# An attention layer on eight cores: the rows of its feature tiles dealt out over the partitions in another order

## The chip, the cores and the metric

The kernel runs on one Trainium2 chip as one program on 8 cores. Each core has TensorE (PE in the profile; PEld is its weight load), VectorE (DVE), ScalarE (ACT), GpSimd (POOL) and SyncE (SP), and moves data between memory (HBM) and its 128 partitions of SBUF by DMA; matmul results are summed in PSUM. The metric is device time of the slowest core, in microseconds (us). Before the change it is 850.88 us, the median of 3 runs (849.53 to 851.86).

## The reference, cut to what matters

One layer (DEPTH is 1) over 256 tokens with 4096 features, all in float32: an RMS norm, one input projection to queries, keys, values and a gate, windowed attention, an output projection added to the input, and a gated embedding added at the end.

```python
h = rms_norm(x, norm_g[i])                       # 256 x 4096
u = h @ w_in                                     # 4096 x (4096 + 1024 + 1024 + 4096)
q, k, v, z = jnp.split(u, [Q_W, Q_W + KV_W, Q_W + 2 * KV_W], axis=-1)
q = rms_norm(q per head, q_g); k = rms_norm(k per head, k_g)
s = q . k * ATTN_SCALE - slopes * |t - s|, masked beyond 128; softmax with a sink column
x = x + (o * silu(z)) @ w_out                    # 4096 x 4096
gate = sigmoid(rms_norm(x, ple_norm_g) @ w_gate) # 4096 x 4096
x = x + (p @ w_proj) * gate
```

A product over the features sums 4096 terms; in which order the features are taken does not change what is computed.

## The kernel before, in words

Four groups of 64 tokens and two halves of the output columns make 8 cores: core c has tokens of group c // 2 and half c % 2. Each core computes keys and values for all 256 tokens, so each core reads nearly all weights itself, in float32. The features are cut into 32 tiles (KT) of 128 rows; a row of a tile is one feature and goes to one partition.

The whole program is one list of *units* (lines 89 to 119). A unit is one load of weights into a ring in SBUF and the matmuls that use it:

- Four *phases* of the input projection, two key/value groups with their queries and gates each: per feature tile a unit "a" (128 x 1024, 512 KB, from w_a) and a unit "b" (128 x 1536, 768 KB, from w_b). That is 128 units of each kind. In phase 0 each tile's tokens (128 x 256, from xT, 128 KB) are loaded ahead of it too.
- The output projection: 128 units "out" of 512 KB. Then the gate: 60 units of 512 KB and 8 of 256 KB, with 4 units "proj".

Each unit goes through the same line of engines. SP issues its DMA into the ring raw_w (line 327), as soon as the ring has room: it waits on lo_done, a count that VectorE raises. ScalarE copies the tile to w_hi in a rounded type (line 420), VectorE computes the rest w_lo = raw - w_hi (line 587), and TensorE multiplies with both (lines 770, 771, and 780 to 782 for keys and values). The ring raw_w holds 11264 columns of 4 bytes in each partition; the ring of w_hi and w_lo holds 5120. SP's order is the order of the list, and every engine walks the same list. The attention of phase p is worked in small pieces between the units of phase p + 1.

The token tile in partition order is used in four places: ScalarE and VectorE scale it with the column of g1 (norm weights, loaded at line 528) into aT, which the input matmuls hold; GpSimd sums its squares and keeps the core's own 64 tokens in xo (line 348); and in the output projection add_x (lines 787 to 794) multiplies xo with an identity matrix, 32 matmuls of 128 columns, so that the input x is added to the sum in PSUM.

Before the change, partition q of a tile holds the tile's row q. A load is one DMA whose source is 128 consecutive rows in HBM (4 KB each in "a", 6 KB in "b", 1 KB in xT).

Of the kernel before, what the change touches and what calls it, by code (L numbers as in the profile page):

```python
# [24 lines left out]
P = 128  # L25
# [27 lines left out]

RAW_COLS, W_COLS = 11264, 5120
X_RING = 8
ATT_A, ATT_B = 6, 7
PROJ_AT = 20
LAST_SMALL = 8
# [87 lines left out]
def encoder_layer(nc, xT, w_a, w_b, w_out, w_gate, w_proj, pT, g1T, g2T, q_gT, k_gT, sink, key_pos, own_pos, out):  # L146
    ctx = ExitStack()
    with ctx:
        def sb(name, shape, dt=F32):
            return ctx.enter_context(nc.sbuf_tensor(name, shape, dt))  # L150

        def sem(name):
            return ctx.enter_context(nc.semaphore(name))
# [16 lines left out]
        xo = sb("xo", [P, KT, OWN])  # L170
# [27 lines left out]
        def x_st(kt):  # L198

            slot = kt % X_RING  # L200
            return S[:, slot, :] if slot < 4 else kvs[:, (slot - 4) // 2, (slot % 2) * SEQ:(slot % 2 + 1) * SEQ]

        dist = sb("dist", [P, SEQ])
        ident, ones = sb("ident", [P, P]), sb("ones", [P, 1])
        g1, g2 = sb("g1", [P, KT]), sb("g2", [P, KT])
# [13 lines left out]
        ps = ctx.enter_context(nc.psum_tensor("ps", [P, 8, N], F32))  # L219
# [3 lines left out]
        hi_done, lo_done, unit_done = sem("hi_done"), sem("lo_done"), sem("unit_done")  # L223
        x_in = [sem(f"x_in{k}") for k in range(X_RING)]
        x_hi, x_lo, x_squared, x_kept = sem("x_hi"), sem("x_lo"), sem("x_squared"), sem("x_kept")
        own_squares, sums_ps, ms_ready, r_ready = sem("own_squares"), sem("sums_ps"), sem("ms_ready"), sem("r_ready")
        g1_in, vec_in, pos_in, p_in = sem("g1_in"), sem("vec_in"), sem("pos_in"), sem("p_in")
# [23 lines left out]
        def raw(u):  # L251
            return raw_w[:, RAW_AT[u]:RAW_AT[u] + UNITS[u].cols]
# [10 lines left out]
        TOP, BOTTOM = slice(0, OWN), slice(OWN, P)  # L263
# [15 lines left out]
        def gate_part_of(u):  # L279
            for part in range(2):  # L280
                i = u - FIRST["gate", part + 1]
                if 0 <= i < 12:
                    return part, i
            return None, None
# [8 lines left out]

        @block.sync
        def _(sp):
            def source(unit):
                if unit.kind == "a":
                    return w_a[unit.part, unit.kt]
                if unit.kind == "b":
                    return w_b[unit.part, unit.kt]  # L300
                if unit.kind == "out":
                    return w_out[unit.part, unit.kt, unit.sub]
                if unit.kind == "proj":
                    return w_proj[unit.sub, unit.kt]
                if unit.part == 0:
                    return w_gate[unit.kt]
                block_of = w_gate[KT + (unit.part - 1) * KT // 2 + unit.kt // 2]
                return block_of[:, unit.kt % 2 * N:unit.kt % 2 * N + unit.cols]

            def store(piece):  # L310
                n = PIECE_NO[piece]
                _, lo, hi, col = piece
                sp.wait_ge(g_out, n + 1)
                sp.dma_start(out[:, col:col + hi - lo], gs[:, col:col + hi - lo]).then_inc(stored, 16)

            for u, unit in enumerate(UNITS):
                if unit.kind == "a" and unit.part == 0:
                    kt = unit.kt
                    if kt >= X_RING:

                        sp.wait_ge(x_lo, kt - X_RING + 1)
                        sp.wait_ge(x_squared, kt - X_RING + 1)
                        sp.wait_ge(x_kept, kt - X_RING + 1)
                    sp.dma_start(x_st(kt), xT[kt]).then_inc(x_in[kt % X_RING], 16)
                if RAW_AFTER[u] > 0:
                    sp.wait_ge(lo_done, RAW_AFTER[u])
                sp.dma_start(raw(u), source(unit)).then_inc(raw_in[u % RAW_SEMS], 16)
                if u == FIRST["gate", 1] + STORE_AFTER:
                    for piece in PIECES[0]:
                        store(piece)  # L330
            for piece in PIECES[1] + PIECES[2]:
                store(piece)
            sp.wait_ge(stored, 16 * len(PIECE_NO))
# [3 lines left out]
        def _(pool):  # L337
# [66 lines left out]
            for piece in PIECES[0] + PIECES[1]:  # L404
                n = PIECE_NO[piece]
                _, lo, hi, col = piece
                part = gs[:, col:col + hi - lo]
                pool.wait_ge(g_sig, n + 1)
                pool.tensor_tensor(part, part, pj[:, col:col + hi - lo], ALU.mult).then_inc(g_mul, 1)
                pool.wait_ge(g_mul, n + 1)  # L410
                pool.tensor_tensor(part, part, x1[:, col:col + hi - lo], ALU.add).then_inc(g_out, 1)
# [3 lines left out]
        def _(act):  # L415
# [104 lines left out]
            def gate_sigmoid(piece):  # L520
                n = PIECE_NO[piece]
                _, lo, hi_, col = piece
                act.wait_ge(r1_ready, 1)
                act.wait_ge(g_sum, n + 1)
                part = gs[:, col:col + hi_ - lo]
                nc.scalar.activation(part, part, ACT.Sigmoid, scale=r1).then_inc(g_sig, 1)

            act.dma_start(g1[:, :], g1T).then_inc(g1_in, 16)
            act.wait_ge(g1_in, 16)

            def small_load(n):
# [15 lines left out]
            for u, unit in enumerate(UNITS):  # L547
# [14 lines left out]
                b = u - FIRST["proj", 0] - 6  # L562
# [4 lines left out]
                part, i = gate_part_of(u)  # L567
# [16 lines left out]
        def _(dve):  # L584
# [167 lines left out]
            for piece in PIECES[2]:  # L752
                n = PIECE_NO[piece]
                _, lo_, hi_, col = piece
                part = gs[:, col:col + hi_ - lo_]
                if n == PIECE_NO[PIECES[2][0]]:
                    dve.wait_ge(g_out, n)
                dve.wait_ge(g_sig, n + 1)
                nc.vector.tensor_tensor(part, part, pj[:, col:col + hi_ - lo_], ALU.mult).then_inc(g_mul, 1)

                dve.wait_ge(g_out, n)
                dve.wait_ge(g_mul, n + 1)
                nc.vector.tensor_tensor(part, part, x1[:, col:col + hi_ - lo_], ALU.add).then_inc(g_out, 1)
# [3 lines left out]
        def _(pe):  # L767
# [19 lines left out]
            def add_x(part, sub):  # L787

                pe.wait_ge(x_kept, KT)
                pe.wait_ge(consts, 3)  # L790
                for b in range(2 * sub, 2 * sub + 2):
                    for k in range(N // P):
                        nc.tensor.matmul(ps[TOP, 4 * part + b, k * P:(k + 1) * P], xo[:, 16 * part + 4 * b + k, :], ident[:, :],
                                         start=False, stop=False)

            def products(u, unit):
# [15 lines left out]
                elif kind == "out":  # L812
# [14 lines left out]
                    if kt == 8:  # L827
                        add_x(part, sub)
# [182 lines left out]
```

## Time and profile before

| | |
|---|---|
| Median of 3 runs | 850.88 us |
| Profiled execution, its own time | 858.62 us |
| Its span (first to last instruction, slowest core, core 7) | 856.8 us |
| Spans of the 8 cores | 849.7 to 856.8 us |
| Bytes moved by the core's DMA engines | 276.07 MB |
| Mean rate over the span | 322 GB/s |
| Busy: PE, DVE, ACT, POOL | 85%, 84%, 71%, 29% |

The profiled execution took 7.74 us more than the median. Its span is 1.8 us short of its own time: what lies around the first and the last instruction. The input phases end at about 534 us of the span, the output projection at about 740 us, the gate at the end.

The profile tells of a busy engine how long it worked, and of a waiting one who ended the wait. Where several engines pass work on in a line, as here, the one that bounds is found by looking at who waits for whom in one stage, and not by the busy shares of the whole.

### The profile page before, as it was taken

The numbers are of one execution on the slowest core, as the hardware profiler recorded it, in microseconds if no ns is written. First come the engines' busy times: TensorE is split into PE (matmuls) and PEld (weight loads), VectorE is DVE, ScalarE is ACT, GpSimd is POOL, SyncE is SP. The second block draws the span as 40 slices with busy tenths as digits, with TensorE's granted clock in tenths as the row PEclk, the third lists the DMA queues.
The fourth block names the chain that finished last, engine by engine and source line by source line (L and its number), as shares of the span: only waits on it lengthen the run. The fifth ranks groups of instructions, "written<-read, shape, count | busy, mean of one in ns | idle before, by whom it ended". The sixth has DMA issues, their size and how long they took to land.

```text
span 856.8 us, 8530 instructions; the slowest of 8 cores (849.7 to 856.8 us)
## 1 busy us (share of the span) xinstructions
PE 728.9 (85%) x2886; PEld 521.1 (61%) x2886; DVE 715.5 (84%) x686; ACT 610.8 (71%) x693; POOL 246.8 (29%) x189
## 2 busy tenths in 40 slices
PE   4877887899999899999899999887787787777687
PEld 3555555688777688777687777565464454444354
DVE  5989999978888878887978878979778788888786
ACT  4666667776776867776866776877866687767665
POOL 3656777154041064041072041062300000000310
PEclk9999999988899888899988899999999999999989
DMA  8999999999999999999999999999999999999993
GB/s 267 321 304 315 327 321 336 330 339 332 333 327 340 332 333 326 339 341 315 342 338 326 341 318 337 335 330 334 297 337 331 320 346 319 338 313 341 317 325 125
DMA packets 71868, 276.07 MB, mean 322 GB/s; under 512 B 8784, under 2 KB 13264, under 8 KB 71824
## 3 DMA queue, kind: packets, MB, share of 16 engines
q1 hardware_dynamic: 70672, 275.28, 97.4%
q10 hardware_dynamic: 1152, 0.24, 0.3%
q8 instruction: 23, 0.38, 0.2%
q14 instruction: 21, 0.17, 0.1%
HBM read 274.97 MB, written 0.52 MB: 322 GB/s over the span
## 4 chain that ended last, share of the span: by engine, by line
DMA 60%; DVE 24%; ACT 9%; PE 4%; issue 2%; SPq 0%; ACTq 0%; DVEq 0%
DMA raw_w<-in_w_b 38%; DVE w_lo L587 20%; DMA raw_w<-in_w_out 15%; ACT w_hi L420 8%; DMA raw_w<-in_w_gate 7%; PE ps L770 1%; PE ps L771 1%; DVE aT L591 1%; DVE qs L619 1%; PE ps L855 1%; PE ps L857 1%; PE ps L856 1%; DVE zs L624 0%; DVE over_aT L693 0%; DVE aT L593 0%
## 5 line engine op out<-in xcount | busy, mean ns | idle before, releaser
L587 DVE TENSOR_TENSOR w_lo<-raw_w,w_hi 128x1024 fp32r<-128x1024 f32 (+1 forms) x456 | 630.7, 1408 | 128.2 <-ACT w_hi L420 126.9
L420 ACT ACTIVATE w_hi<-raw_w 128x1024 fp32r<-128x1024 f32 (+1 forms) x456 | 529.0, 1170 | 230.3 <-DMA raw_w<-in_w_b 122.6
L770 PE MATMUL ps<-w_hi,aT 128*128 128x512 f32 x608 | 261.0, 429 | 37.7 <-DVE w_lo L587 30.4
L771 PE MATMUL ps<-w_lo,aT 128*128 128x512 f32 x608 | 250.0, 411 | 0.0
L770 PEld LDWEIGHTS ps<-w_hi,aT 128*128 128x128 f32 x608 | 122.1, 201 | 100.7 <-DVE w_lo L587 69.8
L770 PE MATMUL ps<-w_hi,goS 128*128 128x512 f32 x256 | 113.4, 443 | 42.8 <-DVE w_lo L587 40.0
L780 PE MATMUL ps<-w_hi,aT 128*128 128x512 f32 x256 | 109.6, 428 | 37.3 <-DVE w_lo L587 33.9
L771 PEld LDWEIGHTS ps<-w_lo,aT 128*128 128x128 f32 x608 | 122.4, 201 | 22.2
L782 PE MATMUL ps<-w_hi,aT 128*128 128x512 f32 x256 | 104.3, 407 | 0.0
L781 PE MATMUL ps<-w_lo,aT 128*128 128x512 f32 x256 | 104.1, 406 | 0.0
L770 PEld LDWEIGHTS ps<-w_hi,goS 128*128 128x128 f32 x256 | 48.9, 191 | 90.6 <-DVE w_lo L587 80.1
L771 PE MATMUL ps<-w_lo,goS 128*128 128x512 f32 x256 | 102.5, 401 | 0.0
L780 PEld LDWEIGHTS ps<-w_hi,aT 128*128 128x128 f32 x256 | 50.9, 199 | 66.0 <-issue 43.6
L782 PEld LDWEIGHTS ps<-w_hi,aT 128*128 128x128 f32 x256 | 50.8, 198 | 11.1
L781 PEld LDWEIGHTS ps<-w_lo,aT 128*128 128x128 f32 x256 | 51.2, 200 | 8.5
L771 PEld LDWEIGHTS ps<-w_lo,goS 128*128 128x128 f32 x256 | 49.4, 193 | 6.8
L355 POOL TENSOR_TENSOR over_P<-over_P 128x256 f32<-128x256 f32 x31 | 49.4, 1593 | 2.4
L390 POOL TENSOR_TENSOR zs<-zs,qs 128x512 f32<-128x512 f32 x4 | 5.2, 1298 | 147.3 <-ACT qs L483 147.3
L367 POOL TENSOR_TENSOR rstd<-ss,mhalf 128x8 f32<-128x8 f32 x4 | 6.6, 1662 | 113.7 <-DVE ss L642 113.7
L401 POOL TENSOR_TENSOR p_raw<-p_raw,mhalf 64x1 f32<-64x1 f32 x1 | 1.5, 1490 | 116.3 <-DVE p_raw L711 116.3
L398 POOL TENSOR_TENSOR goS<-kvs,goS 128x512 fp32r<-128x512 f32 x4 | 8.9, 2230 | 80.2 <-ACT goS L490 80.2
L394 POOL TENSOR_SCALAR zs<-zs,rinv 128x128 f32<-128x128 f32 x16 | 30.3, 1909 | 0.4
(128 smaller groups left out, 509.9 us busy)
## 6 DMA issues: line engine op xcount, KB each, us to landing
raw_w<-in_w_b SPq DMA_DIRECT2D x128, 768.0 KB, 12.5
raw_w<-in_w_a SPq DMA_DIRECT2D x128, 512.0 KB, 12.7
raw_w<-in_w_out SPq DMA_DIRECT2D x128, 512.0 KB, 14.7
raw_w<-in_w_gate SPq DMA_DIRECT2D x60, 512.0 KB, 15.2
S<-in_xT SPq DMA_DIRECT2D x16, 128.0 KB, 14.5
kvs<-in_xT SPq DMA_DIRECT2D x16, 128.0 KB, 14.1
raw_w<-in_w_proj SPq DMA_DIRECT2D x4, 512.0 KB, 15.0
raw_w<-in_w_gate SPq DMA_DIRECT2D x8, 256.0 KB, 12.9
```

The lines of the kernel that those rows point to most:

```text
L355: pool.tensor_tensor(sq_sum, sq_sum, x_sq[:, kt % 2, :], ALU.add).then_inc(own_squares, 1)
L394: last = pool.tensor_scalar(zs[:, j, :], zs[:, j, :], rinv[:, j:j + 1], None, ALU.mult)
L398: pool.tensor_tensor(goS[:, p * HEADS:(p + 1) * HEADS, 1, :], go.rearrange("q (h t) -> q h t", t=OWN), goS[:, p * HEADS:(p + 1) * HEADS, 0 ...
L420: nc.scalar.activation(split(w_hi, u), raw(u), ACT.Copy).then_inc(hi_done, 1)
L587: nc.vector.tensor_tensor(split(w_lo, u), raw(u), split(w_hi, u).bitcast(F32), ALU.subtract).then_inc(lo_done, 1)
L591: nc.vector.scalar_tensor_tensor(aT_rest[:, kt, :], x_st(kt), g1[:, kt:kt + 1], aT_top[:, kt, :].bitcast(F32), ALU.mult, ALU.subtract)
L619: last = nc.vector.tensor_tensor(qs[hh * OWN:(hh + 1) * OWN], low_heads(2, hh, TOP), q_low[:, hh], ALU.add)
L770: nc.tensor.matmul(ps[:, bank, :], stationary, split(w_hi, u, col, N), start=first, stop=False)
L771: return nc.tensor.matmul(ps[:, bank, :], stationary, split(w_lo, u, col, N), start=False, stop=last)
L780: nc.tensor.matmul(ps[:, t, :], top, whi, start=kt == 0, stop=False)
L781: nc.tensor.matmul(ps[:, t, :], top, wlo, start=False, stop=False)
L782: nc.tensor.matmul(ps[:, t, :], rest, whi, start=False, stop=kt == KT - 1)
```

## The change

The 128 rows of a tile of tokens or of input weights are taken as 8 groups of 16 rows (j is the group, e the row within it), and the source of the DMA is read with e ahead of j. Partition 8e + j so gets the tile's row 16j + e. The sizes, the number of DMAs and their order stay as they are. The source of one load was a pattern of 128 rows at one step; it is now 16 starts at a step of one row, each with 8 rows at a step of 16 rows. The destination is the same 128 partitions.

What uses the tile's partition order is changed along with it: g1 is loaded in the same order, and add_x writes its 128 columns of each tile to PSUM in the tile's own order again, so that an output that went to 128 neighbouring columns now goes to 16 runs with a step of 16 columns. The weights of the output projection, of the gate and of proj are read as before. Every engine has the same instructions in the same order as before; only the shapes of these operands differ.

```diff
+SPREAD = 16
...
         def _(sp):
+            def spread(tile):
+
+                return tile.rearrange("(j e) c -> e j c", e=SPREAD)
+
             def source(unit):
-                if unit.kind == "a":
-                    return w_a[unit.part, unit.kt]
-                if unit.kind == "b":
-                    return w_b[unit.part, unit.kt]
+                if unit.kind in "ab":
+                    return spread((w_a if unit.kind == "a" else w_b)[unit.part, unit.kt])
...
-                    sp.dma_start(x_st(kt), xT[kt]).then_inc(x_in[kt % X_RING], 16)
+                    sp.dma_start(x_st(kt), spread(xT[kt])).then_inc(x_in[kt % X_RING], 16)
...
-            act.dma_start(g1[:, :], g1T).then_inc(g1_in, 16)
+            act.dma_start(g1[:, :], g1T.rearrange("(j e) c -> e j c", e=SPREAD))\
+               .then_inc(g1_in, 16)
...
                     for k in range(N // P):
-                        nc.tensor.matmul(ps[TOP, 4 * part + b, k * P:(k + 1) * P], xo[:, 16 * part + 4 * b + k, :], ident[:, :],
+                        columns = ps[TOP, 4 * part + b, k * P:(k + 1) * P].rearrange("t (j e) -> t e j", e=SPREAD)
+                        nc.tensor.matmul(columns, xo[:, 16 * part + 4 * b + k, :], ident[:, :],
                                          start=False, stop=False)
```

## Rows read from the trace of the kernel before

**Rows 1.** The chain that ended last, core 7: share by engine, then by line.
```profile
DMA 60%; DVE 24%; ACT 9%; PE 4%; issue 2%; SPq 0%; ACTq 0%; DVEq 0%
DMA raw_w<-in_w_b 38%; DVE w_lo L587 20%; DMA raw_w<-in_w_out 15%; ACT w_hi L420 8%; DMA raw_w<-in_w_gate 7%; PE ps L770 1%; PE ps L771 1%; DVE aT L591 1%; DVE qs L619 1%; PE ps L855 1%; PE ps L857 1%; PE ps L856 1%; DVE zs L624 0%; DVE over_aT L693 0%; DVE aT L593 0%
```

**Rows 2.** Windows of core 7: start and end, length, busy time per engine, clock, DMA.
```profile
core 7: us, PE busy (x) PEld busy (x) DVE busy (x) ACT busy (x) POOL busy (x), PEclk, DMA share, GB/s
20.00:140.00 120.00, 96.83 (x366) 67.38 (x364) 110.87 (x111) 77.55 (x81) 81.88 (x80) 0.97 0.99 320
140.00:270.00 130.00, 122.76 (x510) 96.69 (x511) 110.30 (x100) 94.52 (x108) 43.86 (x29) 0.92 1.00 333
270.00:400.00 130.00, 123.29 (x505) 95.65 (x503) 107.20 (x91) 96.70 (x108) 37.16 (x20) 0.91 1.00 333
400.00:530.00 130.00, 122.56 (x504) 95.65 (x505) 108.55 (x90) 95.60 (x107) 35.47 (x20) 0.92 1.00 332
...
610.00:740.00 130.00, 100.62 (x401) 63.70 (x400) 105.94 (x99) 95.27 (x108) 9.29 (x6) 0.99 1.00 328
```

**Rows 3.** DMA of core 7: packets, the main queue, issues (KB each, us to landing).
```profile
DMA packets 71868, 276.07 MB, mean 322 GB/s; under 512 B 8784, under 2 KB 13264, under 8 KB 71824
...
q1 hardware_dynamic: 70672, 275.28, 97.4%
...
raw_w<-in_w_b SPq DMA_DIRECT2D x128, 768.0 KB, 12.5
raw_w<-in_w_a SPq DMA_DIRECT2D x128, 512.0 KB, 12.7
raw_w<-in_w_out SPq DMA_DIRECT2D x128, 512.0 KB, 14.7
```

**Rows 4.** Waits of ScalarE, core 7, 140 to 530 us: total, times, longest.
```profile
ACT w_hi L420 <- DMA raw_w<-in_w_b: 88.5, 79, 2.2
ACT w_hi L420 <- DMA raw_w<-in_w_a: 9.7, 24, 1.2
ACT w_hi L420 <- PE ps L771: 3.7, 7, 1.7
```

**Rows 5.** Waits of ScalarE on core 0, 140 to 530 us.
```profile
ACT w_hi L420 <- PE ps L771: 88.5, 142, 2.9
...
ACT w_hi L420 <- DMA raw_w<-in_w_b: 4.2, 4, 1.4
```

**Rows 6.** Windows of core 0, columns as in rows 2.
```profile
20.00:140.00 120.00, 95.84 (x366) 64.90 (x366) 112.00 (x111) 77.70 (x82) 82.85 (x81) 1.00 0.99 322
270.00:400.00 130.00, 127.09 (x508) 105.52 (x508) 107.87 (x91) 97.76 (x108) 33.67 (x20) 0.83 1.00 331
```

**Rows 7.** Span and mean granted clock of cores and dies.
```profile
core 0: 856.1 us, clock 0.904
...
core 7: 856.8 us, clock 0.947
die 0 (median of its cores): 852.5 us, clock 0.894
die 1 (median of its cores): 852.3 us, clock 0.938
```

**Rows 8.** Waits of SP's queue, core 7, whole span.
```profile
SPq L327 <- DVE w_lo L587: 645.5, 437, 5.0
```

**Rows 9.** Line 327 on SP's queue, core 7: issue ns min/median/max; then landing.
```profile
L327 SPq DMA_DIRECT2D raw_w<-in_w_a x128: 327/328/1430, 1.2 to 516.3; - x128
...
DMA to landing us min/median/max: 6.8/13.4/20.7
```

**Rows 10.** Line 793 (add_x), core 7: duration ns min/median/max, first and last start.
```profile
L793 PE MATMUL ps<-ident,xo x64: 272/273/323, 560.3 to 706.2; 128*64 128x128 f32 x64
```

**Rows 11.** Window of core 7 with the lowest rate in phase 0, columns as in rows 2.
```profile
42.00:62.00 20.00, 15.21 (x56) 10.65 (x55) 16.09 (x17) 12.21 (x13) 10.99 (x12) 0.91 0.99 301
```

## The prediction, made before the result was known

> **What bounds the kernel now.** I read the chain of waits first. 60% of the span on it is DMA, and most of that is the loads of w_b, the larger unit of the input phases [rows 1]. A chain follows one way back among several that may be equally long, so the next view is the windows by stage. From 140 to 530 us core 7 moves 332 to 333 GB/s at a DMA share of 1.00: in this stretch the DMA engines have packets in hand all the time. TensorE is busy 122.6 to 123.3 us of each 130, VectorE 107 to 110 [rows 2]. The third view says who ends ScalarE's waits, because ScalarE is the first engine that touches a loaded tile: on core 7 it waits 98.2 us (88.5 + 9.7) for loads and 3.7 for TensorE [rows 4]. So core 7 is bound by its loads.
>
> Core 0 must be read too, since the time is that of the slowest core and it is only 0.7 us shorter than core 7 [rows 7]. There the same view is turned round: in the same 390 us ScalarE waits 88.5 us for TensorE to free the ring of split weights and 4.2 us for w_b [rows 5]. The windows say why: core 0's mean granted clock is 0.83 where core 7's is 0.91, and TensorE is busy 127.09 us of 130 [rows 6, 2]. Both cores move almost the same (331 and 333 GB/s). So in three of the four input phases two limits stand next to each other: memory on die 1, TensorE on core 0. Phase 0 is different: 320 and 322 GB/s, clock 0.97 to 1.00, VectorE busy 111 to 112 of 120 us [rows 2, 6]; the token loads are extra there.
>
> **The change part by part.** The change touches 128 loads of "a", 128 of "b" and 32 of tokens, hence the stretch up to about 530 us; I count from 20 us, when the loads run at full share: 510 us. It adds no instruction, DMA or wait.
>
> *Packets.* The main queue's 70672 packets are, to the last one, one per row and sixteen more per transfer: 488 loads of 128 rows (128 "a", 128 "b", 128 "out", 68 gate, 4 proj, 32 of tokens), 5 stores of the core's 64 rows, and 493 x 16: 62464 + 320 + 7888 = 70672 [rows 3]. A row stays one contiguous run, so their number and sizes stay. Cost 0.
>
> *Issue on SP.* The source pattern has one more level. An issue takes 328 ns in the median and 1430 at most [rows 9]. Such a pattern does not occur before, so I bound it by these two: 0 to 1.1 us more per load. A pair of units moves 1.31 MB, which at 333 GB/s takes 3.9 us, and needs two issues; SP waits 645.5 us of the span for ring room [rows 8]. Even 2 x 1.43 us fits into 3.9 us. And a load lands 12.5 us after its issue, of which moving its own 768 KB takes 2.4 us at 333 GB/s [rows 3, 2]: about 10 us of queue hide a later start. I take 0; if that cover were gone it would be 1.1 us on each of 256 loads, 282 us, which nothing here suggests.
>
> *The rate.* This is the term that decides. In the same moment the sixteen slices of a load now read 16 neighbouring rows, 64 KB in "a", where before they read rows that lie eight apart (32 KB apart in "a", 48 KB in "b"), if a slice is eight neighbouring partitions. No row shows the new order, so I bound it from both sides. The trace does have two steps: the output projection has only 4 KB rows, 32 KB apart, and runs at 328 GB/s; the input phases, three fifths of whose bytes are 6 KB rows 48 KB apart, at 332 to 333 [rows 2]. Distance and row length hardly matter between these two. From below: on core 0 better loads can only give back the 4.2 us for which ScalarE waits on them [rows 5], since TensorE ends last; and in phase 0 at most the 8.0 us in which VectorE is idle (120 - 112.00) [rows 6]. Sum -12.2 us. From above: the worst 20 us of phase 0 ran at 301 GB/s at a share of 0.99 [rows 11]; at that rate 510 us at 333 would take 510 x (333/301 - 1) = 54 us more. Between the ends I take 0, the nearest row being the one of the other step at an equal rate.
>
> *add_x.* Its 32 matmuls leave 64 records of 273 ns [rows 10], 17.5 us of TensorE if none overlaps. A step of 16 columns in PSUM does not occur before; bounds 0 and a doubling, 17.5 us. It falls into 560 to 706 us, where TensorE is idle 29 of 130 us (130 - 100.62) and DMA share is 1.00 [rows 2]. The loads hide it: 0. Without that cover 17.5 us.
>
> *Sum.* 856.8 + 1.8 around the span = 858.6 us for a profiled execution, plus 0. The runs' median stands 7.7 us lower, so 850.9, rounded to 851.
>
> **The rivals.**
>
> *B, the rate rises.* If the rows open in memory are shared by several slices, loads get quicker. Phase 0 would come up from 322 to 333 GB/s, 120 x (1 - 322/333) = 4.0 us, and core 0 gets its 4.2 us: -8.2, 843 us. For it: core 7's 98.2 us of waiting on loads [rows 4]. Against it: the two steps of before run alike, and on core 0 TensorE is next at once, unless its clock rises. The Trainium skill, "DMA: Bandwidth & Descriptors", section "Latency and other measured facts", has a rule of this kind: rows of partitions that lie large powers of two apart are read slower, 207 GB/s at 512 KiB and 103 at 4 MiB, and it infers that streams in step meet in the same channels. If that reached down to 32 KiB, this change would cure it; by that rule "a" and "out" at 32 KiB should be slower than "b" at 48 KiB, and the trace shows 328 against 333, hardly a sign.
>
> *C, the rate falls a little.* Sixteen slices within 64 KB of memory crowd into one place where they were spread over 512 KB. Price: the rate of phase 0 of core 7, 320 for 333, in the other three phases: 390 x (333/320 - 1) = +15.8, 867 us. For it: core 7 has no reserve at all, and each per cent of rate lost there is 5.1 us in 510; below 331 GB/s it is a measurable loss. Against it: each row is still a run of 4 or 6 KB.
>
> *D, two DMA engines write to the same part of SBUF.* The source's outermost count is now 16 where it was 128. If the transfers are therefore split over the DMA engines in another way, the engines' writes can collide, whatever memory does. Price: the 301 GB/s of [rows 11] throughout, +54, 905 us. For it: the share of 1.00 leaves the engines no spare time [rows 2]. Against it: the destination pattern is the same 128 partitions. The Trainium skill bears on this: by "DMA: Bandwidth & Descriptors", section "The descriptor swizzle", an engine's eight rows go to partitions such as 0 to 3 and 32 to 35, which by "SBUF — State Buffer", section "Door 1: The DMA port swizzle", are one port; eight neighbouring partitions would be two ports, each shared with another engine. No run here shows which split is used.
>
> *E, the change doesn't do what it says:* if a slice isn't eight neighbouring partitions, the rows read together are only partly neighbours. The time is that of no change, 851.
>
> **How the numbers follow.** A measurement of this kernel tells some 0.3% (2.6 us) from no change. A (rate as before) 0.37 and E 0.05, both 851 us, 848 to 854 by themselves; B 0.24; C 0.21; D 0.13. Of A and E together 0.38 stays within 0.3%, 0.02 falls on either side. Faster: 0.24 + 0.02 = 0.26. Same: 0.38. Slower: 0.21 + 0.13 + 0.02 = 0.36. The range goes down to 840, short of the bound of -12.2 (839), and up to 880, which takes in C with a rate of down to 310 GB/s in three phases (390 x (333/310 - 1) = 29). What is left out is D and a little of B and C, less than 2 in 10.
>
> **What would show it.** The main queue again with 70672 packets, or the packet step is wrong. Line 327's issues at 328 ns; several times that would put the issue step in doubt. In the windows from 140 to 530 us: 331 to 335 GB/s for A; under 328 for C; near 300 with a share of 1.00 for D. In the waits, ScalarE on core 0 still held by TensorE; if it comes to wait for loads instead, the rate fell. For B phase 0 should come near 333 GB/s; if the later phases shorten on core 0 as well, its clock must have risen, which I have not counted. add_x's records: 273 ns or more, with no DMA share below 0.99 around them. The prediction is wrong if the time leaves 848 to 854 and the rate of the input phases is the cause, and wrong in its cover if the time moves at an unchanged rate.

## The result, and the profile after

The changed kernel is slower: 956.96 us, the median of 4 runs (934.0 to 999.96), against 851.37 us for the kernel before beside it. The ratio is 1.0988, 95% interval 1.0953 to 1.1022; it takes only the two shorter runs (934.0 and 937.93) as undisturbed, though the granted clock is much the same in the two longer ones (0.96 to 0.99 for 0.97 to 0.98). The prediction was 851 us with a range of 840 to 880.

The profiled execution took 937.93 us; its slowest core is now core 1, with a span of 936.1 us. On the page of that core, the granted clock, the DMA share in tenths and the rate in the 40 slices of 23.4 us:

```profile
PEclk9998989999999999999999999999999999899979
DMA  8999999999999999999999999999999999999993
GB/s 203 232 235 245 248 252 262 267 280 325 297 284 292 296 309 303 311 313 311 336 317 262 262 261 263 277 317 340 338 331 337 329 333 339 330 333 334 366 392 133
```

The DMA line looks as it did before, and the rate line does not. It begins at 203 to 245, climbs to between 284 and 336 in the middle of the input phases, falls back to 262, and stands at 329 to 340 from 632 us on, soon after the first loads of the output weights (607.8 us), which are not changed. The windows of core 1 say the same in numbers (columns as in [rows 2]), and below them two of core 0:

```profile
20.00:140.00 120.00, 82.08 (x279) 55.71 (x278) 81.11 (x86) 58.52 (x62) 42.20 (x60) 0.91 1.04 242
140.00:270.00 130.00, 100.17 (x406) 70.84 (x406) 97.20 (x91) 79.04 (x90) 42.24 (x46) 1.00 1.03 285
270.00:400.00 130.00, 109.57 (x457) 80.90 (x456) 96.86 (x80) 87.70 (x100) 28.67 (x19) 0.99 1.03 302
400.00:530.00 130.00, 112.34 (x463) 82.67 (x462) 100.19 (x85) 89.71 (x102) 30.04 (x19) 0.99 1.03 302
530.00:610.00 80.00, 62.94 (x268) 45.70 (x266) 52.31 (x47) 48.23 (x48) 6.80 (x5) 1.00 1.03 267
690.00:820.00 130.00, 106.15 (x415) 68.94 (x415) 110.19 (x105) 101.27 (x121) 9.87 (x6) 0.96 1.00 334
```
```profile
20.00:140.00 120.00, 79.33 (x278) 53.21 (x278) 79.83 (x86) 58.37 (x61) 40.38 (x60) 0.94 1.04 243
270.00:400.00 130.00, 118.26 (x504) 88.34 (x503) 107.24 (x89) 96.27 (x110) 31.11 (x19) 1.00 1.02 332
```

The bytes that core 1 did not move account for the whole loss of the profiled execution, 79 us of span (936.1 - 856.8). Against [rows 2] it is short of 78, 48, 31 and 30 GB/s in the four windows, and of 66 (333 - 267) in the 80 us that come on top. Divided by 333 GB/s that is 28 + 19 + 12 + 12 + 16 = 87 us. The last issue of a unit "a" stands at 603.1 us where it stood at 516.3 [rows 9]: 87 us later. The rest of the program takes 333 us after that point, where it took 340: 87 - 7, some 80 us.

Core 0 comes back to its old rate, 332 GB/s, by 270 us, and core 1 does not: the loss differs from core to core (spans 887.9 to 936.1 us) and from run to run. Core 0 is no longer bound by TensorE. Its waits of ScalarE from 140 to 530 us, against [rows 5]:

```profile
ACT w_hi L423 <- DMA raw_w<-in_w_b: 97.8, 77, 2.0
ACT w_hi L423 <- DMA raw_w<-in_w_a: 7.4, 22, 0.6
ACT w_hi L423 <- PE ps L775: 6.6, 6, 2.9
```

From 270 to 400 us TensorE is now busy 118.26 us of 130 where it was 127.09, and the granted clock is 1.00 where it was 0.83 [rows 6].

The packets, the issues and add_x on core 1, to be held against [rows 3], [rows 9] and [rows 10] (minimum, median, maximum in ns; the line numbers of the kernel are three to five higher than before):

```profile
q1 hardware_dynamic: 70672, 275.28, 99.6%
...
raw_w<-in_w_b SPq DMA_DIRECT2D x128, 768.0 KB, 15.2
raw_w<-in_w_a SPq DMA_DIRECT2D x128, 512.0 KB, 15.4
raw_w<-in_w_out SPq DMA_DIRECT2D x128, 512.0 KB, 14.4
```
```profile
L330 SPq DMA_DIRECT2D raw_w<-in_w_a x128: 536/537/1713, 1.5 to 603.1; - x128
...
L330 SPq DMA_DIRECT2D raw_w<-in_w_out x128: 327/328/998, 607.8 to 808.8; - x128
```
```profile
L798 PE MATMUL ps<-ident,xo x64: 272/273/323, 651.2 to 791.4; 128*64 128x128 f32 x64
```

Same packets, same add_x; an issue of the new form costs 537 ns instead of 328.

The trace also records each packet, that is each row. Their durations in ns, core 0, from 20 to 480 us, worked out from those records (percentiles; "at the floor" is within 4% of the shortest usual time, 159 ns for 4 KB and 234 ns for 6 KB; "over twice" is over 2.1 times that):

```
                    4 KB rows ("a")                            6 KB rows ("b")
                    mean   5%  50%  75%  95%  floor  over 2x   mean   5%  50%  75%  95%  floor  over 2x
before              193    159 159  159  419  0.85   0.077     295    234 234  244  614  0.75   0.092
after               222    172 212  244  307  0.01   0.010     325    258 311  353  447  0.01   0.001
16 starts, old rows 220    169 213  246  291  0.02   0.006     337    255 326  376  449  0.01   0.002
32 starts, old rows 194    159 159  159  435  0.85   0.077     292    234 234  239  607  0.76   0.087
32 starts, dealt    209    159 159  159  541  0.83   0.103     280    234 234  234  576  0.83   0.070
only b dealt        182    159 159  159  329  0.90   0.049     312    234 234  275  708  0.72   0.121
only a dealt        224    159 159  159  613  0.78   0.131     273    234 234  234  533  0.85   0.059
```

Before, three quarters or more of the rows pass at the floor, and a few wait very long: two to four times the floor and more. After, hardly a row passes at the floor, and hardly one takes over twice the floor. I read that as something that two share at every moment, and not as a memory with some slow places. The reading led to the first experiments.

### The profile page after: what moved, and what is told of

Same layout as the page of the kernel before. It is cut to its first block, busy times and chain, and to the rows that moved or that the text cites. A ratio compares the mean times of both kernels' runs of the same rounds, so it can differ in the third digit from the quotient of the medians.

```text
span 936.1 us, 8530 instructions; the slowest of 8 cores (887.9 to 936.1 us)
## 1 busy us (share of the span) xinstructions
PE 738.6 (79%) x2886; PEld 506.5 (54%) x2886; DVE 711.0 (76%) x686; ACT 610.8 (65%) x693; POOL 213.9 (23%) x189
## 3 DMA queue, kind: packets, MB, share of 16 engines
q1 hardware_dynamic: 70672, 275.28, 99.6%
## 4 chain that ended last, share of the span: by engine, by line
DMA 71%; DVE 15%; ACT 9%; PE 4%; issue 1%; SPq 0%; ACTq 0%; DVEq 0%
DMA raw_w<-in_w_b 52%; DVE w_lo L591 13%; DMA raw_w<-in_w_out 12%; ACT w_hi L423 8%; DMA raw_w<-in_w_gate 6%; PE ps L774 1%; PE ps L775 1%; PE ps L860 1%; PE ps L862 1%; PE ps L861 1%; DVE qs L623 0%; DVE over_aT L697 0%; DVE zs L628 0%; ACT L475 0%; ACT S L475 0%
## 5 line engine op out<-in xcount | busy, mean ns | idle before, releaser
L775 PE MATMUL ps<-w_lo,aT 128*128 128x512 f32 x608 | 247.3, 407 | 0.0
L774 PEld LDWEIGHTS ps<-w_hi,aT 128*128 128x128 f32 x608 | 117.6, 194 | 210.4 <-DVE w_lo L591 182.2
L775 PEld LDWEIGHTS ps<-w_lo,aT 128*128 128x128 f32 x608 | 119.0, 196 | 20.6
L785 PE MATMUL ps<-w_lo,aT 128*128 128x512 f32 x256 | 102.8, 401 | 0.0
L784 PEld LDWEIGHTS ps<-w_hi,aT 128*128 128x128 f32 x256 | 50.2, 196 | 64.3 <-issue 35.6
L786 PEld LDWEIGHTS ps<-w_hi,aT 128*128 128x128 f32 x256 | 49.7, 194 | 11.6
L785 PEld LDWEIGHTS ps<-w_lo,aT 128*128 128x128 f32 x256 | 50.4, 197 | 8.4
L358 POOL TENSOR_TENSOR over_P<-over_P 128x256 f32<-128x256 f32 x31 | 36.5, 1179 | 2.4
L412 POOL TENSOR_TENSOR over_aT<-over_aT 64x512 f32<-64x512 f32 x3 | 19.5, 6489 | 57.3 <-ACT over_aT L529 57.3
```

The lines of the kernel that those rows point to most:

```text
L358: pool.tensor_tensor(sq_sum, sq_sum, x_sq[:, kt % 2, :], ALU.add).then_inc(own_squares, 1)
L774: nc.tensor.matmul(ps[:, bank, :], stationary, split(w_hi, u, col, N), start=first, stop=False)
L775: return nc.tensor.matmul(ps[:, bank, :], stationary, split(w_lo, u, col, N), start=False, stop=last)
L784: nc.tensor.matmul(ps[:, t, :], top, whi, start=kt == 0, stop=False)
L785: nc.tensor.matmul(ps[:, t, :], top, wlo, start=False, stop=False)
L786: nc.tensor.matmul(ps[:, t, :], rest, whi, start=False, stop=kt == KT - 1)
```

## The experiments

Two theories were set against each other. S, the split: a source of 16 starts gives each DMA engine eight neighbouring partitions, and two engines then write into the same part of SBUF. M, memory: sixteen slices that read close together get in each other's way.

### 16 starts with the row order of before

Partition 8e + j takes row 8e + j again. After every eight rows the host leaves a row of padding, so that the source stays a pattern of 16 starts by 8 rows. (Padding after every four rows costs nothing that shows, see 32 starts with the row order of before.)

```diff
-                    return w_a[unit.part, unit.kt]
+                    return w_a[unit.part, unit.kt][:, 0:8, :]
...
+    def nine(a):
+        return _np.pad(a.reshape(KT, 16, 8, a.shape[-1]), ((0, 0), (0, 0), (0, 1), (0, 0)))
```
(the same for w_b and xT)

> Partition 8e+j takes row 8e+j as before the change, but the source is written as 16 starts of 8 rows (on the host every eight rows of tokens and input weights are followed by one row of padding, so that the two levels stay apart). Memory is read in the order of before, each slice 8 rows in a row; only the form of the source pattern is that of the changed kernel. Theory S (the split: a source of 16 starts gives each DMA engine eight neighbouring partitions, and two engines write into the same part of SBUF): as the changed kernel, 920 to 1000 us, phase 0 near 240 GB/s, later input phases 285 to 335, issues of 537 ns. Theory M (memory: sixteen slices that read within 64 KB get in each other's way): as before the change, 848 to 856 us, 333 GB/s.

Measured: 934.96 us, the median of 4 (912.64 to 958.61), against 854.23 for the kernel before on the same chip. Two windows of core 0, the slowest of the profiled execution, which took 912.64 us:

```profile
20.00:140.00 120.00, 80.53 (x282) 54.85 (x283) 82.76 (x90) 60.04 (x62) 32.82 (x60) 0.94 1.04 248
...
270.00:400.00 130.00, 116.45 (x491) 87.23 (x492) 103.96 (x87) 93.14 (x104) 34.67 (x19) 0.99 1.02 325
```

248 and then 325 GB/s, and in the packet table its row is that of the changed kernel. The rows are taken in the order of before. So the form of the source alone brings most of the loss, and with it the missing floor: the four runs lie 58 to 104 us above 854.23, 81 us in the median (934.96 - 854.23). Which engine reads which rows can have changed with the form, so this run does not yet take memory out of the question; the loads alone, below, do.

### Crowded reads with the form of before

```diff
+            def crowd(tile):
+                (step, rows), inner = tile.ap
+                return bass.AP(tile.tensor, tile.offset, [[step // 4, rows], inner])
...
-                    return w_a[unit.part, unit.kt]
+                    return crowd(w_a[unit.part, unit.kt])
```
(the same for w_b)

> The kernel before with the source of the input weights' loads set to a row step of a quarter row: 128 starts, 1 KB apart in a and 1.5 KB in b, each still one run of 4 or 6 KB, so that the slices of one load crowd into 64 to 128 KB of memory. It leaves out three quarters of the input weights (the rows overlap), the bytes moved are the same. The form of the pattern is that of before. Theory S: as before the change, 848 to 856 us, 333 GB/s in the input phases. Theory M: slower as the changed kernel is, over 900 us.

Measured: 878.91 us, ratio 1.028 (1.0261 to 1.0298). Neither theory had this: crowding costs something, but 2.8% and not 10%. Two windows of core 0:

```profile
20.00:140.00 120.00, 93.47 (x352) 63.49 (x351) 105.78 (x107) 74.14 (x77) 69.73 (x77) 0.99 0.99 317
270.00:400.00 130.00, 115.77 (x484) 86.03 (x483) 103.59 (x87) 92.10 (x104) 30.33 (x19) 0.99 0.99 319
```

By its packet records four fifths of the rows are still at the floor (0.83 of both sizes). Its rows overlap, so the same bytes are read several times, which the change does not do. It shows that crowded reads cost something, less than the form does; it does not measure the change's own order.

### 32 starts, dealt as the change deals them

```diff
-SPREAD = 16
+SPREAD = 32
```

> The changed kernel with 32 starts of 4 rows in place of 16 of 8: partition 4e+j takes row 32j+e. Theory S, if each engine gets two neighbouring starts, hence again eight neighbouring partitions: as the changed kernel, 920 to 1000 us. Theory S, if an engine gets two starts that lie 32 partitions apart: no collision, 848 to 856 us or the gain that was hoped for from neighbouring rows. Theory M: the slices read within 32 neighbouring rows, no better than the changed kernel, over 900 us.

Measured: 872.24 us, ratio 1.0198 (1.0179 to 1.0218). Most rows are at the floor again (0.83 in the table). With 32 starts of 4 rows the loss of the floor is gone, though the pattern has as many levels and its issue takes 535 ns; what is left is about 2%.

### 32 starts with the row order of before

The first experiment again with 32 starts of 4 rows and a row of padding after every four.

```diff
-                    return w_a[unit.part, unit.kt]
+                    return w_a[unit.part, unit.kt][:, 0:4, :]
```
(the same for w_b and xT)

> Partition 4e+j takes row 4e+j as before the change; the source of tokens and input weights is written as 32 starts of 4 rows, kept apart by a row of padding after every four. It has the form of the kernel with 32 starts and the memory order of before. If the 2% that the kernel with 32 starts lost come from the order in memory: as before the change, 848 to 858 us, with issues of 535 ns. If they come from the three-level form itself (the longer issue): 865 to 880 us.

Measured: 856.53 us, ratio 1.0012 (0.9994 to 1.003). Its issues (core 3):

```profile
L327 SPq DMA_DIRECT2D raw_w<-in_w_a x128: 534/535/1540, 1.5 to 514.9; - x128
```

In the packet table it is the kernel before. So neither the longer issue nor the padding costs anything that can be measured, and the 15.7 us between this kernel and the dealt one (872.24 - 856.53) are the price of the order in memory. The two ran on different chips; each held against the kernel before on its own chip, the price is 16.2 us ((872.24 - 854.23) - (856.53 - 854.70)).

### 8 starts

```diff
-SPREAD = 16
+SPREAD = 8
```

> The changed kernel with 8 starts of 16 rows: partition 16e+j takes row 8j+e. It asks whether the outermost count of the source sets how many of the 16 DMA engines share a load. Theory S: 8 engines work on the input loads, DMA share near 0.5 and at most about 210 GB/s there; 172 MB at 200 GB/s are 860 us for the input phases instead of 515, total about 1190 us or more. Theory M: all 16 engines at a share of 1.0, 920 to 1000 us as the changed kernel.

Measured: 1199.96 us, one run. The page's rate line (slices of 30 us), the main queue and a window of its slowest core, core 2:

```profile
GB/s 118 126 129 143 184 209 206 208 209 210 211 211 211 210 203 207 212 209 212 211 210 211 211 212 209 212 210 209 211 246 329 338 335 334 341 331 332 338 368 192
```
```profile
q1 hardware_dynamic: 68368, 275.27, 62.7%
```
```profile
270.00:400.00 130.00, 90.53 (x320) 63.54 (x320) 71.19 (x65) 60.31 (x71) 17.58 (x16) 0.89 0.51 211
```

A share of 0.51 and 211 GB/s: half of the engines work, so the source's outermost count, 8, sets how many engines share a load. The packets say the same: 2304 fewer than 70672, eight fewer for each of the 288 changed loads. The Trainium skill, "DMA: Bandwidth & Descriptors", section "Why a DMA increments its semaphore by 16 and not by 1", has this rule: the largest number up to 16 that divides the slowest dimension of both sides; the trace agrees, with 0.51 for 8 starts. And the line starts at 118, reaches 209 after 150 us, and then stays at 203 to 212: first a little over half of the later rate and then all of it, at a share of 0.5 from 30 us on, inside phase 0 and with nothing changed in the program.

### Rows of b alone, and of a alone, in dealt order

The row that a partition gets stays as before the change: the host lays a tile's row 4e + j at place 32j + e, the load reads 32 starts.

```diff
+            def dealt(tile):
+                return tile.rearrange("(j e) c -> e j c", e=32)
...
-                    return w_b[unit.part, unit.kt]
+                    return dealt(w_b[unit.part, unit.kt])
```
(with the host's order to match; the second kernel does it for w_a instead)

> The kernel before with the rows of b alone in another order in memory (the host lays row 4e+j of a tile at place 32j+e, the load reads 32 starts of 4 rows, so that partition 4e+j gets row 4e+j): the 32 starts read neighbouring rows of 6 KB, everything else as before. With 32 starts for all loads the packets of 6 KB took 280 us/1000 in the mean for 293 before and those of 4 KB 209 for 194. If each kind's change is due to its own order: b gains 4.5% of its three fifths, 510 us x 0.6 x 0.045 = 14 us less where the loads bound, half of it on cores that TensorE bounds: 838 to 850 us. If the two only share one sum (what b gains a loses): 848 to 858 us.

> The same for a alone: the 32 starts read neighbouring rows of 4 KB, b and tokens as before. If each kind's change is due to its own order: a loses 8% of two fifths, 510 us x 0.4 x 0.08 = 16 us, 865 to 875 us. If the two only share one sum: 850 to 860 us.

Measured: b alone 859.83 us, ratio 1.0052 (1.0033 to 1.0071); a alone 864.29 us, ratio 1.0108 (1.0079 to 1.0138). The expected gain from b is refuted, and so is the idea that the two only share one sum; a alone comes near its own-order case (865 to 875 us). In the packet table the kind that is dealt gets slower (b 295 to 312, a 193 to 224) and the other kind gets quicker (193 to 182, 295 to 273). So in the kernel with both dealt, "b" probably looked quicker only because "a" held back more. The two losses, 5.1 and 9.6 us against 854.70, make 14.7 us, near the 15.7 us from above. Neighbouring rows cost in both sizes.

### Rows farther apart

The host lays the input weights by partition, so that the rows of one load are 128 and 192 KB apart.

```diff
-                    return w_a[unit.part, unit.kt]
+                    return w_a[unit.part][:, unit.kt, :]
```
(the same for w_b, with the host's order to match)

> The other way round: the host lays the input weights by partition, so that a partition's rows of all 32 tiles follow each other, and the rows of one load lie 128 KB (a) and 192 KB (b) apart. Source of 128 starts as before. If crowding in memory costs and distance helps: faster than before, 835 to 848 us, limited by TensorE. If only the crowded order differs: 848 to 858 us. If a large step between rows costs: over 860 us.

Measured: 863.74 us, ratio 1.0096 (1.0069 to 1.0124). The hoped-for gain is refuted. Both neighbouring rows (1.0198) and rows 128 to 192 KB apart (1.0096) are slower than the order of the kernel before.

### Three small loads ahead

If two engines collide because they go in step, putting one of them out of step should help.

```diff
+            for n, k in enumerate((12, 8, 4)):
+                at, slot = 64 * (n // 2), 16 * (n % 2)
+                scratch = xo[at:at + 4 * k, slot:slot + 16, :].rearrange("q k t -> q (k t)")
+                sp.dma_start(scratch, w_a[3, n][0:k, 0:4, :]).then_inc(ahead, 16)
```
(in the kernel with 16 starts and the old row order, where GpSimd waits for the three loads before its first tile; the second kernel has 16, 16, 16 for 12, 8, 4)

> The kernel with the row order of before and 16 starts of 8 rows, with three small loads ahead of everything else (12, 8 and 4 starts of 4 rows of 4 KB, into space that is overwritten later). If the outermost count sets how many engines work, the first gives four rows to engines 0 to 11, the second to 0 to 7, the third to 0 to 3, so that each engine e of 0 to 3 and of 8 to 11 is four rows out of step with engine e + 4. Theory S, in the form that engines e and e + 4 write to the same two parts of SBUF, four rows to the one and then four to the other: they start out of step, the rate of 20 to 140 us rises from 240 to 248 GB/s to over 290, and the total falls to 870 to 910 us. If other engines share, or the collision isn't one of engines that go in step: 240 to 250 GB/s there and 912 to 960 us, as without the three loads.

> The same with three small loads of 16 starts of 4 rows each: more bytes ahead, but every engine gets the same number of rows, so that none is put out of step. Theory S: as without them, 240 to 250 GB/s from 20 to 140 us and 912 to 960 us. If what the three loads of the other kernel change is only the start (a later first tile, a queue filled earlier): as that kernel.

Measured: 966.12 us (919.59 to 999.71) with the shift, 948.57 us (942.76 to 998.61) without. No gain in the total. In the profile with the shift, from 20 to 140 us, core 6 came up to 303 GB/s and the others stand at 235 to 267; without the shift all eight stand at 241 to 254. Cores 6 and 1 with the shift:

```profile
20.00:140.00 120.00, 94.33 (x348) 63.63 (x346) 103.34 (x106) 73.43 (x77) 63.30 (x75) 0.97 1.03 303
```
```profile
20.00:140.00 120.00, 80.66 (x274) 54.69 (x272) 76.72 (x83) 57.95 (x60) 32.53 (x60) 0.91 1.04 235
```

Inconclusive: the forecast of over 290 GB/s came true on one core, and one program ran there at both rates. So the disputed cost was measured by itself.

### Loads alone: the same source into two sets of partitions

All engines but SP idle; six stages of loads with a full wait between them.

```diff
+            every = lambda slot: slot
+            stage(sp, 48, 128, 1, every)
+            stage(sp, 48, 16, 8, every)
+            stage(sp, 48, 32, 4, every)
+            stage(sp, 48, 64, 2, every)
+            stage(sp, 128, 8, 4, lambda slot: slot[0:32])
+            stage(sp, 128, 8, 4, lambda slot: slot[0:64:2])
```

> Nothing but loads of w_b (rows of 6 KB), in six stages with a wait for all loads between them, so that the engines start each stage in step; no product is computed and the output is not the layer's. Stages 1 to 4: 48 loads of 768 KB to partitions 0 to 127, written as 128 starts of 1 row, 16 of 8, 32 of 4, 64 of 2, rows in the order of before. Stages 5 and 6: 128 loads of 192 KB written as 8 starts of 4 rows, with one and the same source, in stage 5 into partitions 0 to 31, in stage 6 into every second one of 0 to 63. Theory S (an engine gets the rows of its starts, so that in stage 6 engine e takes partitions 8e to 8e+6; partitions 4c to 4c+3 and 32 more are one part of SBUF, that takes the rows of one engine at full speed): stage 1 and 3 at 325 to 340 GB/s, stage 2 at 220 to 270, stage 5 at 200 to 210 (8 engines at full speed), stage 6 at 105 to 150, engines e and e + 4 being in each other's way. If a pattern with few starts is slow by its form: stage 5 no faster than stage 6. If the sharing is not one of partitions: stages 5 and 6 alike.

One window inside each stage, core 2 (columns: POOL busy, clock, DMA share, GB/s):

```profile
60.00:110.00 50.00, 0.00 (x0) 1.00 1.00 332
170.00:220.00 50.00, 0.00 (x0) 1.00 1.02 233
310.00:360.00 50.00, 0.00 (x0) 1.00 1.00 340
450.00:490.00 40.00, 0.00 (x0) 1.00 1.00 333
570.00:620.00 50.00, 0.00 (x0) 1.00 0.51 212
700.00:750.00 50.00, 0.00 (x0) 1.00 0.51 130
```

128, 32 and 64 starts run alike (332, 340, 333); 16 starts run at 233 (by the packet records, 224 to 272 on the eight cores). The last two lines decide. The form of the source, the row count, the memory addresses and the share are the same; only the partitions written differ, and the rate is 212 against 130. Memory cannot be the reason. Nor can it be the small number of starts, which runs at 212, or the step of two partitions in the destination, since on core 0 the sixth stage runs as fast as the fifth:

```profile
680.00:730.00 50.00, 0.00 (x0) 1.00 0.51 210
```

By the packet records, cores 1 to 4 took the sixth stage at 130 to 144 GB/s and cores 0, 5, 6 and 7 at 206: the same stage has two rates, and what chooses between them is not shown. In stage 5 all eight cores are at 207 or 208.

The stages have 8 starts and the changed kernel 16; the packets tie the two together. On the four slow cores of stage 6 at most 0.08 of the rows are at the floor and the mean is 344 to 380 ns; on the four others it is 0.95 or more and 239 ns. With 16 starts (stage 2) at most 0.01 are at the floor and the mean is 362 to 442 ns.

The Trainium skill has a map of the partitions. By the Trainium skill, "SBUF — State Buffer", section "Door 1: The DMA port swizzle", partitions 4c to 4c + 3 and the four that lie 32 higher are written through one port. By the Trainium skill, "DMA: Bandwidth & Descriptors", section "The descriptor swizzle", a load to 128 partitions gives each engine just these eight. If an engine gets eight neighbours instead with 16 starts, they lie on two ports, and by that map engines e and e + 4 (e from 0 to 3 and from 8 to 11) share the same two. The stages agree with the map: by it stage 5 puts each engine on a port of its own and ran at 207 or 208 GB/s everywhere, and stage 6 puts engines e and e + 4 on the same two and fell to 130 to 144 on four cores. No trace here records which engine wrote which partitions, so that last link is inferred.

### Loads alone: which engines share

16 starts throughout, with other small loads ahead of a stage.

```diff
+            for turn in range(2):
+                stage(sp, 48, ())
+                stage(sp, 48, (8,))
+                stage(sp, 48, (12, 8, 4))
```

> Loads alone again, all of 16 starts of 8 rows of 6 KB into partitions 0 to 127, 48 in a stage; the output is not the layer's. Three kinds of stage, each twice: nothing ahead; one load of 8 starts of 4 rows ahead, so that engines 0 to 7 get four rows more than 8 to 15; three loads of 12, 8 and 4 starts of 4 rows ahead, so that each of the engines 0 to 3 and 8 to 11 is four rows out of step with engine e + 4. All rows have one size, and each stage's queue is filled at once. Theory S with pairs e and e + 4: 225 to 275 GB/s in the first two kinds, 310 or more in the third. If the pairs were e and e + 8: the second kind comes up and the third does not (both get eight rows more). If being out of step does not matter: all three at 225 to 275. It also tells why the three small loads did little ahead of the layer: there the queue was still empty when they ran, and the rows have three sizes.

The rate of each stage on each core, from the packet records (GB/s):

```
core      0    1    2    3    4    5    6    7     0    1    2    3    4    5    6    7   mean
none     228  232  235  234  240  242  233  244   232  246  233  236  225  245  240  243   237
8        223  262  227  238  232  232  231  235   230  232  230  230  226  229  228  230   232
12,8,4   256  266  232  267  228  232  229  277   233  282  228  315  231  243  255  264   252
```

The forecast of 310 or more came true once in 16. The third kind is still the only one that moves, 252 against 237 and 232, and it is the one that is meant to put engine e out of step with e + 4; 8 of its 16 stages passed 250, 1 of the second kind's and none of the first's. Which engines share is supported by that, not proved; an offset of four rows is plainly not all that it takes. Here two windows of core 3, one of the first kind and one of the third:

```profile
500.00:600.00 100.00, 0.00 (x0) 1.00 1.02 237
...
800.00:900.00 100.00, 0.00 (x0) 1.00 0.98 304
```

No kernel of these beat the kernel before; the best, 32 starts in the old order, equals it.

## Why the prediction was wrong, point by point

- **What bounds** held. Core 7's loads were the limit, core 0 was held by TensorE. That core 0 had no use for quicker loads did not come into play, since loads became slower on every core.
- **Packets** held: 70672 again.
- **Issue on SP** held: the median of 537 ns lies between the bounds (328 and 1430; the longest, 1713, does not), and 32 starts in the old order showed 535 ns at no loss (1.0012).
- **add_x** held: 273 ns, and the DMA share around it is 1.00.
- **The rate** is the step that failed, by its bounds and by the value: it was taken as 0, with +54 us as the upper bound, and in the profiled execution the lost bytes are worth 87 us. I chose 0 "the nearest row being the one of the other step at an equal rate". Both steps of before have 128 starts; between them only distance and row length vary. They could speak for memory and said nothing of the split. The step also reckoned with slices of eight neighbouring partitions before the change, and the experiments speak for such slices only after it. The bound from above, 301 GB/s, came from loads of 128 starts as well; with 16 starts phase 0 ran at 242 and the later phases of core 1 at 285 to 302.
- **Rival D** is the mechanism that the runs support: two DMA engines write to the same part of SBUF. I gave it 0.13 and 905 us; its sign came, near 300 GB/s at a share of 1.03 on core 1 and ScalarE of core 0 waiting for loads. Its cause, the form of the source, costs 58 to 104 us by itself (81 in the median), where its price was +54. The reason that I held against it, "the destination pattern is the same 128 partitions", did not count: into the same 128 partitions the loads alone ran at 332, 340 and 233 GB/s with 128, 32 and 16 starts.
- **Rival C** was there as well: with the form's cost taken out, neighbouring rows are slower to read, by 16 us. That this is near the +15.8 of the prediction is luck, as that price was phase 0's rate carried over to the other phases, and the 16 us were measured with 32 neighbouring rows and not with 16. The chance of 0.21 treated C as an alternative to D, where the two can stand together.
- **Rival B** was refuted: no dealt order was faster, nor was the one with the rows farther apart.
- **Rival E** did not occur: its time is that of no change. By what the stages suggest, slices are eight neighbouring partitions with 16 starts, which is just what made the split bad.
- **The chances** followed from the rate step. The range stopped at 880 because D's price was left outside of it as the 2 in 10.

What stays open: why neighbouring and far rows of memory are both slower than 128 consecutive ones, which engines share with 16 starts, and what brings a load from the slow rate to the fast one. How the 105.6 us of the medians divide between the two causes in the changed kernel itself can't be given closer than the two differences measured apart, 58 to 104 and 16 us, since its own runs spread over 66 us.

## What to carry to other kernels

When the source of a load is rearranged, look at the count of its outermost level as well as at the addresses: for a load to all 128 partitions, 128, 64 or 32 starts kept every engine at full speed here, 16 starts cost about three tenths of the rate (233 for 332 GB/s) and 8 starts left half of the engines idle. Read the rate beside the DMA share; a share of 1.00 or over says that packets are in hand, not how fast they move. The durations of single packets told the two cases apart here: with 16 starts hardly a row was at the floor and hardly one beyond twice of it, and with 128 most were at the floor and a few very long. Where two parts of an edit act on different resources, price them apart: here one cost 58 to 104 us and the other 16, and a rival for each was on the list, as if only one could be true.

## What was unexpected of the hardware

- One load can run at two rates, and each can last. One and the same stage ran at 130 to 144 GB/s on four cores and at 206 on four others, and the load with 8 starts went from 118 to 209 GB/s in 150 us by itself.
- The DMA share was highest where the rate was low: 1.04 at 242 GB/s, where it was 1.00 at 333.
- One core moves more when another moves less. In the last full slice of the changed kernel, from 889 us on, core 1 reaches 392 GB/s, core 0 having ended at 887.9 us; from 580 to 620 us, each counted from its own start, core 0 runs at 380 and core 1 at 273. With all at work no slice of the kernel before passed 350. The Trainium skill, "HBM Reference", section "Specifications (TRN2)", says that the two cores of a domain share its bandwidth and that one alone measures well above its share; the 392 GB/s agree, if cores 0 and 1 are such a pair.
- A source of two row levels takes 535 to 547 ns to issue in the median, with 16 or 32 starts, where one level takes 328 to 336.
